# Neighbourhood attention by groups of 8 columns and 16 rows, with whole bias tables and row sums from a column of ones

**Profiler page.** One profiled execution on the slowest core, in us unless ns is written; L12 is line 12 of the kernel. 1 busy time (PEld: TensorE's weight loads), 2 busy tenths in 40 slices (PEclk: granted clock), 3 DMA queues, 4 the chain that ended last, 5 costly groups with the idle time before them and its releaser, 6 DMA issues.

```text
span 867.8 us, 12113 instructions; the slowest of 8 cores (857.8 to 867.8 us)
## 1 busy us (share of the span) xinstructions
PE 840.9 (97%) x4572; PEld 714.2 (82%) x4572; DVE 569.2 (66%) x954; ACT 344.6 (40%) x678; POOL 402.9 (46%) x276
## 2 busy tenths in 40 slices
PE   6999999999999998999999999999999999999987
PEld 5888888888888887899888788888889988888765
DVE  4569999999987876878521386226655575755343
ACT  5632023222233237888433123223434355635431
POOL 0002222222232548788746966342222973985662
PEclk9999999999989999999999999999999999999989
DMA  8831124634455156887686686645533551333741
GB/s 246 293 98 49 48 54 141 173 81 110 146 139 171 46 198 169 233 247 214 200 254 189 197 277 206 200 144 157 170 127 102 150 158 54 106 111 114 174 129 41
DMA packets 63187, 132.66 MB, mean 153 GB/s; under 512 B 10713, under 2 KB 23641, under 8 KB 63001
## 3 DMA queue, kind: packets, MB, share of 16 engines
q1 hardware_dynamic: 62553, 130.18, 50.5%
q0 software_dynamic: 576, 1.70, 0.8%
HBM read 97.98 MB, written 32.31 MB: 150 GB/s over the span
## 4 chain that ended last, share of the span: by engine, by line
PE 83%; DMA 4%; POOL 4%; issue 4%; DVE 3%; ACT 2%; SPq 0%; DVEq 0%; ACTq 0%; POOLq 0%
PE ie_ps L240 18%; PE ie_ps L243 15%; PE gt_ps L1749 10%; PE op_ps L1473 8%; PE od_ps L2383 7%; PE na_ps_pv L1050 3%; PE ie_ps L741 3%; PE od_ps L2582 3%; PE gt_ps_p L1765 3%; PE od_ps L2393 2%; PE gt_ps_kv L1785 2%; DMA w_raw<-wall 2%; PE na_ps_t L1032 2%; POOL w_lo_part L173 2%; POOL w_hi_part L171 2%
## 5 line engine op out<-in xcount | busy, mean ns | idle before, releaser
L187 POOL TENSOR_TENSOR w_lo_part<-w_raw,w_hi_part 128x1024 fp32r<-128x1024 f32 x34 | 81.6, 2411 | 187.9 <-ACT w_hi_part L180 187.8
L640 DVE SCALAR_TENSOR_TENSOR ie_ps<-ie_u,ie_wconv,ie_ps 128x1024 f32<-128x1024 f32 x120 | 154.4, 1287 | 2.7
L240 PE MATMUL ie_ps<-rows_hi,w_lo_part 128*128 128x512 f32 x224 | 87.5, 391 | 0.0
L240 PE MATMUL ie_ps<-rows_hi,w_hi_part 128*128 128x512 f32 x224 | 87.5, 391 | 0.0
L240 PE MATMUL ie_ps<-rows_lo,w_hi_part 128*128 128x512 f32 x224 | 87.5, 391 | 0.0
L173 POOL TENSOR_TENSOR w_lo_part<-w_raw,w_hi_part 128x1024 fp32r<-128x1024 f32 x34 | 84.0, 2472 | 2.7
L171 POOL TENSOR_TENSOR w_hi_part<-w_raw,zero 128x1024 fp32r<-128x1024 f32 x34 | 67.4, 1983 | 30.2 <-PE od_ps L2383 18.3
L243 PE MATMUL ie_ps<-w_hi_part,rows_hi 128*128 128x512 f32 x192 | 77.0, 401 | 0.0
L243 PE MATMUL ie_ps<-w_hi_part,rows_lo 128*128 128x512 f32 x192 | 76.2, 397 | 0.0
L243 PE MATMUL ie_ps<-w_lo_part,rows_hi 128*128 128x512 f32 x192 | 76.2, 397 | 0.0
L180 ACT CAST w_hi_part<-w_raw 128x1024 fp32r<-128x1024 f32 x42 | 43.7, 1050 | 60.9 <-DMA w_raw<-wall 60.9
(11 more groups left out here) (330 smaller groups left out, 2212.0 us busy)
## 6 DMA issues: line engine op xcount, KB each, us to landing
w_raw<-wall SPq DMA_DIRECT2D x72, 512.0 KB, 4.4
w_flat<-x_fm SPq DMA_DIRECT2D x16, 256.0 KB, 11.1
ie_x<-x SPq DMA_DIRECT2D x8, 512.0 KB, 11.8
w_hi_part<-k_parts SPq DMA_DIRECT2D x8, 512.0 KB, 8.2
w_hi_part<-q_parts SPq DMA_DIRECT2D x8, 512.0 KB, 8.8
op_in<-x SPq DMA_DIRECT2D x8, 512.0 KB, 6.4
x<-op_in SPq DMA_DIRECT2D x8, 512.0 KB, 3.3
gt_x<-x SPq DMA_DIRECT2D x16, 256.0 KB, 4.7
```

The costliest lines, as they stand in the source:

```text
L187: pool.tensor_tensor(g.W[1][:, slot, off:off + QCOLS], g.raw[:, n % 2, :], g.W[0][:, slot, off:off + QCOLS].bitcast(F32), ALU.subtract).th ...
L240: mm = pe.matmul(psum[:, bank(u)], w_at(g, name, a, k * HALF + c * P, P), g.XT[m][:, k, b * 512:(b + 1) * 512], start=i == 0, stop=i == 3 ...
L640: dve.scalar_tensor_tensor(ps_c, ubuf[:, cc, s:TOK + s], wconv[:, cc, s:s + 1], ps_c, ALU.mult, ALU.add).then_inc(taps, 1)
```

**Starting point.**

- median of three runs: 866.93 us
- the profiled execution's own time: 869.57 us
- its span: 867.8 us
- spans of the 8 cores: 857.8 to 867.8 us
- granted TensorE clock, mean of each core: 0.98 to 0.992
- TensorE busy: 840.9 us, 97%
- VectorE, ScalarE, GpSimd busy: 569.2, 344.6, 402.9 us
- moved by DMA: 132.66 MB

**Task.**

```python
GRID_W, NA_HEADS, NA_HEAD_DIM, NA_WIN_ROWS, NA_WIN_COLS = 64, 8, 64, 8, 16

def _neighbourhood_attention(q, k, v, rpb):   # idx: 8 x 16 keys around each query, clipped at the edges
    ...
        kg = jnp.take(k, idx_r, axis=1)
        vg = jnp.take(v, idx_r, axis=1)
        bias = rpb[:, dr_r[None, :, None], dc[:, None, :]].reshape(h, GRID_W, n_keys)
        sc = jnp.einsum('bwhd,bwlhd->bhwl', q_r, kg).astype(jnp.float32) * scale + bias.astype(jnp.float32)[None]
        a = jax.nn.softmax(sc, axis=-1).astype(v.dtype)
        return jnp.einsum('bhwl,bwlhd->bwhd', a, vg)

def _even_mixer(h, w_in, rpb, dw_w, dw_b, cln_g, cln_b, w_out):
    z = h @ w_in
    q, k, v, g_a, u_a, u_b, g_b = _split(z, EVEN_SPLITS)
    a_out = _neighbourhood_attention(...) * jax.nn.silu(g_a)
    ...   # a depthwise convolution branch on u_a, u_b, g_b
    return jnp.concatenate([a_out, u], axis=-1) @ w_out
```

**Modification.** A tile is 8 columns by all 16 rows, so the keys of tile t are the chunks t - 1, t and t + 1, two chunks for the first and the last tile: 22 a head for 24. Q, K and V are kept in this order in DRAM; Q and K are stored for two blocks at a time. Each head's table comes whole from DRAM (128 x 896), and GpSimd builds none. V has two more columns, of ones, so the products with V give the row sums too. A pair's products are evicted by one copy and one addition; GpSimd multiplies by the reciprocal of the sums once a head. The diff, cut to its core:

```diff
--- before.py
+++ after.py
@@ -96,11 +96,11 @@
         d = lambda name, *shape: self.nc.dram_tensor(name, list(shape), F32).ap()
         self.q = d("q_parts", 2, HALF, TOK)
         self.k = d("k_parts", 2, HALF, TOK)
-        self.v = d("v_by_window", GRID, 4, NBLK, HALF)
+        self.v = d("v_by_group", NA_T, P, HALF)
         self.gate_a = d("gate_a", TOK, HALF)
         self.gate_b = d("gate_b", TOK, HALF)
 
-        self.attn = d("attn", TOK, HALF)
+        self.attn = d("attn_by_group", NA_T, P, HALF)
         self.o = d("o_half", TOK, HALF)
         self.x1 = d("x1", TOK, D)
...
@@ -362,23 +381,18 @@
     def dest(u, part):
         n, j = names[u // UPN], u % UPN
         if n in ("q", "k"):
-            c, b = FM_ORDER[j]
+            return (g.q if n == "q" else g.k)[part, c * P:(c + 1) * P]
         return tiles_of(g.gate_a if n == "ga" else g.gate_b, j)
 
-    def by_tile(n, ap):
-        if n == "q":
-            return ap.rearrange("p (m c r) -> p r m c", m=4, r=8)
-        if n == "k":
-            return ap.rearrange("p (b c r) -> p b r c", b=2, r=4)
-        return ap
-    def from_rows(n, ap):
-        if n == "q":
-            return ap.rearrange("p (r m c) -> p r m c", m=4, r=8)
-        if n == "k":
-            return ap.rearrange("p (b r c) -> p b r c", b=2, r=4)
-        return ap
+    def both_blocks(ap, s):
+        return ap[:, s % 4 & 2:(s % 4 & 2) + 2].rearrange("p a c -> p (a c)")
+    def grouped(ap, s):
+        return both_blocks(ap, s).rearrange("p (g b r c) -> p b g r c", g=NA_T, b=NB, r=8)[:, s % 2]
+    def from_rows(ap):
+        return ap.rearrange("p (r g c) -> p g r c", r=8, g=NA_T)
 
     @g.block("in_even").sync
@@ -414,13 +428,15 @@
                     sp.wait_ge(mixed, j + 1)
                 else:
                     sp.wait_ge(ev_dve, by_dve[u + 1])
-                sp.dma_start(dest(u, 1), stage[:, slot[u] % 4]).then_inc(stored[slot[u] % 4], 16)
-                if kd == "copy":
-                    sp.dma_start(dest(u, 0), stage_hi[:, hi_slot[u] % 4].bitcast(F32)).then_inc(hi_stored[hi_slot[u] % 4], 16)
+                if kd == "gate":
+                    sp.dma_start(dest(u, 1), stage[:, slot[u] % 4]).then_inc(stored[slot[u] % 4], 16)
+                elif slot[u] % 2:
+                    sp.dma_start(dest(u, 1), both_blocks(stage, slot[u])).then_inc(stored[slot[u] % 4], 16)
+                    sp.dma_start(dest(u, 0), both_blocks(stage_hi, hi_slot[u]).bitcast(F32)).then_inc(hi_stored[hi_slot[u] % 4], 16)
             if kd == "v":
                 sp.wait_ge(ev_act, by_act[u + 1])
                 for i in range(2):
-                    sp.dma_start(g.v[:, 2 * j % 4 + i, j // 2, :],
+                    sp.dma_start(grid_row(g.v, 2 * j + i),
                                  stage_hi[i * GRID:(i + 1) * GRID, hi_slot[u] % 4].bitcast(F32)).then_inc(hi_stored[hi_slot[u] % 4], 16)
...
             else:
-                s, n = hi_slot[u], names[u // UPN]
-                if s >= 4:
-                    act.wait_ge(hi_stored[s % 4], hi_out(s % 4, u))
-                dst = stage_hi[:, s % 4].bitcast(F32) if kd == "v" else stage_hi[:, s % 4]
-                if kd == "v" and j == 0:
-                    act.wait_ge(scaling, 5)
-                act.activation(by_tile(n, dst), from_rows(n, ps[:, bank(u)]), ACT.Copy,
-                               scale=half_r[:, j:j + 1] if kd == "v" else SCALE[n]).then_inc(ev_act, 1)
+                s = hi_slot[u]
+                slot_free(act, hi_slot, u, hi_stored)
+                if kd == "v":
+                    if j == 0:
+                        act.wait_ge(scaling, 5)
+                    act.activation(stage_hi[:, s % 4].bitcast(F32), ps[:, bank(u)], ACT.Copy, scale=half_r[:, j:j + 1]).then_inc(ev_act, 1)
+                else:
+                    act.copy(grouped(stage_hi, s), from_rows(ps[:, bank(u)])).then_inc(ev_act, 1)
             if u == 2:
                 squares(1)
@@ -589,7 +603,8 @@
             if u == 4:
                 dve.wait_ge(rows_r, 2)
             dve.wait_ge(mm_done, u + 1)
-            dve.tensor_tensor(ps[:, bank(u)], ps[:, bank(u)], R[:, block_of(u)], ALU.mult).then_inc(rescaled, 1)
+            dve.scalar_tensor_tensor(ps[:, bank(u)], ps[:, bank(u)], SCALE.get(names[u // UPN], 1.0), R[:, block_of(u)],
+                                     ALU.mult, ALU.mult).then_inc(rescaled, 1)
 
         for k in range(KC):
 
         def low_unit(u):
-            sl, n = slot[u] % 4, names[u // UPN]
             dve.wait_ge(ev_act, by_act[u + 1])
-            if slot[u] >= 4:
-                dve.wait_ge(stored[sl], 16 * (slot[u] // 4))
-            dst, src = by_tile(n, stage[:, sl]), from_rows(n, ps[:, bank(u)])
-            high = by_tile(n, stage_hi[:, hi_slot[u] % 4].bitcast(F32))
-            parts = [(slice(None), slice(None), i) for i in range(4)] if n == "q" else [(slice(None), i) for i in range(2)]
-            for at in parts:
-                low = dve.scalar_tensor_tensor(dst[at], src[at], SCALE[n], high[at], ALU.mult, ALU.subtract)
-            low.then_inc(ev_dve, 1)
+            slot_free(dve, slot, u, stored)
+            dve.tensor_tensor(grouped(stage, slot[u]), from_rows(ps[:, bank(u)]), grouped(stage_hi, hi_slot[u]).bitcast(F32),
+                              ALU.subtract).then_inc(ev_dve, 1)
 
         def finish(t):
...
 
-W0 = (0, 8, 24, 32)
-COLTYPE = (0, 1, 1, 2)
-NA_T = 2 * 4
+NA_T = 8
 NA_U = NA_T // 2
-NA_TILE = [(b, cb) for cb in range(4) for b in range(2)]
-NA_QPOS = [4 * b + cb for b, cb in NA_TILE]
-NA_K = 3
+NA_TABLE = 7 * P
+VW = P + 2
+def chunks_of(t):
+    return range(max(t - 1, 0), min(t + 2, NA_T))
+def keys_of(t):
+    return P * len(chunks_of(t))
+def table_of(table, t):
+    first = 0 if t == 0 else 5 * P if t == NA_T - 1 else 2 * P
+    return table[:, first:first + keys_of(t)]
+def score_products(pe, dst, K, Q1, Q2, t):
+    n, first = keys_of(t), P * chunks_of(t)[0]
+    pe.matmul(dst[:, 0:n], Q1[:, t * P:(t + 1) * P], K[:, first:first + n], start=True, stop=False)
+    return pe.matmul(dst[:, 0:n], Q2[:, t * P:(t + 1) * P], K[:, first:first + n], start=False, stop=True)
 
 
...
-        if b == 0:
-            pool.wait_ge(self.xt_in, 16)
-            pool.wait_ge(self.rowm_in, 16)
-        row_masked(pool, self.T[:, b], self.xt, self.rowm, b).then_inc(self.tabled, 1)
+def by_group(ap):
+    return ap.rearrange("g p d -> p g d")
+def grid_row(ap, r):
+    return ap[:, 8 * r:8 * (r + 1)]
 
 
...
-            def load_xt(h):
-                if h >= 2:
-                    sp.wait_ge(first_tabled if h == 2 else tabled, 2 if h == 2 else 2 * (h - 2))
-                sp.dma_start(xt[h % 2].rearrange("p a k -> p (a k)"), g.xt3[h]).then_inc(xt_in[h % 2], 16)
+            def load_table(h):
+                sp.wait_ge(minned, NA_T * (h - 1))
+                sp.dma_start(T[h % 2], g.na_tables[h]).then_inc(table_in[h % 2], 16)
...
-                for w in range(4):
-                    sp.dma_start(vraw[:, NBLK * w:NBLK * (w + 1), cols],
-                                 g.v.rearrange("c r b d -> (c r) b d")[4 * W0[w]:4 * W0[w] + P, :, hp * P:(hp + 1) * P][:, :, cols]).then_inc(v_in, 16)
+                sp.dma_start(vraw[:, :, cols], by_group(g.v)[:, :, hp * P:(hp + 1) * P][:, :, cols]).then_inc(v_in, 16)
...
-                sp.wait_ge(normed, 2 * NA_U * (hp + 1))
-                for b in range(NB):
-                    sp.dma_start(g.attn.rearrange("(b r m c) d -> b c r m d", b=NB, r=8, m=4)[b, :, :, :, hp * P:(hp + 1) * P],
-                                 out[:, hp % 2, 4 * b:4 * b + 4]).then_inc(attn_out[hp % 2], 16)
+                sp.wait_ge(normed, 2 * (hp + 1))
+                sp.dma_start(by_group(g.attn)[:, :, hp * P:(hp + 1) * P], out[hp % 2][:]).then_inc(attn_out[hp % 2], 16)
...
             for h in range(HEADS):
                 if h + 2 < HEADS:
-                    load_xt(h + 2)
+                    load_qk(h + 2)
+                    load_table(h + 2)
                 if h % 2 == 0 and h >= 2:
                     store(h // 2 - 1)
-                if h == 0:
-                    load_qk(2)
-                if 0 < h and h + 2 < HEADS:
-                    load_qk(h + 2)
...
-            def table(h):
-                s = h % 2
-                pool.wait_ge(xt_in[s], 16 * (h // 2 + 1))
-                if h >= 2:
-                    pool.wait_ge(minned, NA_T * (h - 1))
-                for b in range(2):
-                    row_masked(pool, T[s][:, b], xt[s], rowm, b).then_inc(tabled, 1)
...
+            def norm(h):
+                at = out[h // 2 % 2][:, :, h % 2 * DH:h % 2 * DH + DH]
+                pool.wait_ge(added, NA_U * (h + 1))
+                pool.wait_ge(inverted, h + 1)
+                pool.tensor_tensor(at, at, rinv[:, h % 2].rearrange("p (t o) -> p t o", o=1).broadcast_to([P, NA_T, DH]),
+                                   ALU.mult).then_inc(normed, 1)
+            pool.wait_ge(*projected)
+            for s in range(2):
```

(152 more changed lines are left out.)

134 lines of the change are left out of this document (57 added, 77 removed).

**Forecast.** The prediction took TensorE to bound the kernel where the change acts, in the attention. It summed -6.7 us for TensorE, -3.5 for stalls and +0.7 for the later norm to -9.5, giving 857.4 us, range 850.5 to 863.5.

**Outcome.** New time over old: 0.984, so faster.

The changed kernel took 852.48 and 853.03 us, where the kernel before took 865.58 to 866.93 us: a ratio of 0.984, with a 95% interval of 0.982 to 0.987, 13.5 us less.

A forecast was written before the change was run, and what follows sets the result against it.

The forecast's parts named there:

- 22 chunks of 24 give back 6.7 us: First layer's attention: scores, transposes and products with V shrink, a pair takes 2.49 us for 2.70, over 32 pairs.
- The stalls give back 3.5 us: Attention's head starts: with tables whole by DMA, 3 to 4 us of TensorE stalls behind GpSimd's table work go.
- Stalls of 2 us at the reload of Q stay or move: Attention: Q's reload, 10.88 us in flight, has only 10 us to hide it, so 2 us of stalls remain.
- The feared case: Attention: each head's table, K and Q take 13 us to land; six heads make 18 us of new stalls, 875 us.
- Lighter evictions of the products with V only take load off engines with slack: Attention: fewer VectorE and ScalarE instructions in the evictions only relieve engines with slack; no term in the sum.
- GpSimd's norm of the last head costs the output projection's start at most 1 us: Start of the output projection: the last head's later norm on GpSimd delays it at most 1 us, summed as +0.7.
- The projections keep their time: Projections before and after the attention: full on TensorE, they should keep their time.

**Why the prediction was right, and where it missed.**

The forecast was 857.4 us, in a range of 850.5 to 863.5; the kernel took 852.48 and 853.03 us, in the range and 4 to 5 us below the forecast.

Main cause, as measured: the attention of the first layer takes 80.9 us for 96.7. Of these 15.8 us, 8.0 come from taking GpSimd's table building out (7.4 from median to median): in the kernel before, with its tiles and evictions kept, the tables read straight from DMA and the loads in the new order, it took 88.7 us. The new order took away waits for Q of 0.5 us in the median and 2.0 at most, so most of the 8.0 is the tables. 7.1 us are two chunks of 24: the changed kernel with 24 chunks took 88.0. The rest, 0.7, is the shape of the tiles, the layouts, the ones and the evictions together.

- TensorE bounds the attention, and 22 chunks of 24 give back 6.7 us, at 2.49 us a pair: right. A head takes 9.90 us after the change, 9.96 by the estimate, and the chunks alone measured 7.1.
- The stalls give back 3.5 us: the right mechanism, mis-sized. This is the term that failed. What the attention takes beyond TensorE's own 86.4 us was 10.3 us before and is 1.7 after (80.9 less 79.2), so the term was 8.6. The prediction took most of VectorE's 16.1 us of idle for slack and priced what was left. TensorE's idle fell from 6.6 us in the median of the cores (5.1 to 8.5) to 1.8. The wait for VectorE's minimum, most of it behind late tables, was 2.4 to 4.4 us of it before and 1.0 after, which is what the prediction had counted; the waits for the transposes' low parts, for the evictions and for Q were left out. So was the clock: on four of eight cores TensorE ran 6.8 us at the 1.2 GHz level behind a late table, which costs about 3.4 us more (an estimate: half of the 6.8), and others had low clock at the end of the attention, 2.4 us lost in the median of all. The slowest attention before, 103.1 us, is on a core with two such stretches. The last 1.4 us of the 8.6 are not told apart.
- Stalls of 2 us at the reload of Q stay or move: wrong. They were 1.8 and 2.0 us on two cores before and 0 to 0.7 on the others, and none is left on any, though 10 us, not 10.8, hide the load. The feared case, table, K and Q of a head landing in 13 us and 18 us of new stalls, did not happen: K lands in 5.7 us where it took 8.2.
- Lighter evictions of the products with V only take load off engines with slack: right. With the old ones put back, and 20.5 us more on ScalarE, the attention took 81.2 us.
- GpSimd's norm of the last head costs the output projection's start at most 1 us: too low, and not the only cost there. The output projection went from 115.6 to 119.4 us. TensorE idled 3.1 us in its first 40 us, as the mean of the cores, where it had idled 0.4. Of this, 1.5 us are the second quarter of its weights, up to 3.0 us late on five cores: it stood behind a store that waits for the norm of head 5. Three cores then ran 6.8 us at 1.2 GHz. With the old evictions, and no norm on GpSimd, 0.1 us of this wait was left. Another 1.4 us are gates and mixes, which had been 0.3. They are no smaller (2.1 us) in the changed kernel with 24 chunks and its attention of 88.0 us, so the shorter attention does not explain them; the read-back of the attention's rows by two transfers to a tile, which holds the gates up in SyncE's queue, fits, but no run changes it alone. With the weights asked for first their wait went, those for gates and mixes grew from 1.5 to 2.3 us, and the whole moved by 2.6 us, within the spread of the runs.
- The projections keep their time: not so for the input projection, 3.2 us less in the median of the two profiled executions, but how much of this is the change's they do not show. VectorE, which runs the convolution beside it, had 48 subtractions for the low parts of Q and K and now has 16. Its groups on the tile that they write, before and after, ns as lowest, median and highest:

```profile
L654 DVE SCALAR_TENSOR_TENSOR ie_stage<-ie_ps,ie_stage_hi x48: 382/416/631, 118.8 to 240.8; 128x128 f32<-128x128 f32 x32, 128x256 f32<-128x256 f32 x16
```

```profile
L662 DVE TENSOR_TENSOR ie_stage<-ie_ps,ie_stage_hi x16: 677/681/691, 120.2 to 234.3; 128x512 f32<-128x512 f32 x16
```

That is 19.8 us of work for 10.9. The Trainium skill, "VectorE: DVE Perf Modes", section "The TRN2 errata — SBUF-src ops pay a fixed extra latency per instruction", has it that an instruction with its source in SBUF pays a fixed extra cost, so small tiles pay it often. Here one of two sources is in SBUF and the other in PSUM, and the rows point the same way: a quarter of the elements, 128 for 512, take 0.41 us and not a quarter of 0.68. With the old subtractions TensorE can wait for the convolution at 262 to 266 us, as on core 3 of the kernel before with tables by DMA, between 255 and 275 us:

```profile
PE ie_ps L724 <- DVE ie_u L640: 2.8, 1, 2.8
```

Six of that kernel's cores and one of the kernel before waited there for 0.9 us or more, and none of the 48 cores profiled with the new ones. On the chip of that run no granted clock of 0.81 disturbed this comparison: its input projection took 317.6 us in the median, and 315.3 on 14 cores of the three kernels run there with the new subtractions (24 chunks, the old evictions, early weights), those that had no such clock either: 2.3 us less. In the pair before and after, the clock alone could make the difference: the execution before had stretches at 0.81 in the input projection on every core, which cost 2.8 to 8.7 us (an estimate: their length times 0.19), the one after had none, and only one core before waited there for over 0.3 us.

So the sum, -9.5 us, was too small mainly by the stalls (-8.6 for -3.5). An input projection that was 2 to 3 us faster, for 0, and an output projection that was 3.8 us slower, for 0.7, nearly cancel, and that is luck. The stretches of the two profiled executions add up to more than the 13.5 us of the runs, 16.7; the low clock of the one before is in them.

**What to carry to other kernels.**

Where a loop is full on TensorE and its stretch is longer than its passes, the difference is the size of the waits, and most of it can be taken away: price it as passes times pace against the stretch (86.4 against 96.7 us here), on every core, and not by the one stall that is seen best. Work that GpSimd does once a head, and that is hidden inside the head, can still hold TensorE at the head's start; tables that come ready from DRAM were cheaper here than 5.3 us of GpSimd. And look at what the next stage asks for behind the last stores, and at how many transfers: a norm that comes later and a layout that is read back in two pieces stand in the same queue as its weights and gates.

**What the runs showed of the hardware.**

- A gap of 1.5 us on TensorE, at the first head's end before the change, was followed by 6.8 us at a granted clock of 0.5 on four of the eight cores, and by none on the other four, with the same instructions. With the tables by DMA the gap was gone, and so was this stretch; but at the end of that kernel's attention three cores ran 6.8 us at 0.5 with no wait over 0.4 us in the 75 us before.
- ScalarE's read of its accumulator shows as 205 ns each, 12.5 us in all; with the old evictions put back ScalarE had 20.5 us more work in all, and the attention took 0.3 us more.
- A product with a moving operand of 130 columns takes what one of 128 takes: 12 of them last 1.29 us in both kernels.
- SyncE issues the three transfers that read the attention's rows back in 4.4 us, and the six of the changed layout in 6.8 us (medians of the cores).
